# Six groups of the gate half's product between index scores, bias lines stored in pieces between weight loads, first attention's weights exchanged over two steps

**Trace summary.** How to read it: one execution, slowest core, us unless ns; L and a number is a source line. 1 busy time by engine, 2 the same in 40 slices (tenths; PEclk the granted TensorE clock), 3 DMA queues, 4 the chain that set the end, 5 groups by cost and what they waited for, 6 DMA issues and landing times.

```text
span 2518.9 us, 34099 instructions
## 1 busy us (share of the span) xinstructions
PE 2410.1 (96%) x11680; PEld 1986.5 (79%) x11680; DVE 1704.6 (68%) x2859; ACT 1182.7 (47%) x2025; POOL 1466.0 (58%) x813
## 2 busy tenths in 40 slices
PE   7899999998999999999999999989999999999997
PEld 5689888776777878888778887878777888778886
DVE  5469998676776596555666577167787565666676
ACT  5442633565664374444333336255666444433331
POOL 2111578555554139887678642456636888577951
PEclk9999999999999999999999999989999999999999
DMA  5390544833545624554644444657563545754343
GB/s 147 67 133 26 126 105 140 249 101 91 164 128 184 222 68 142 162 158 146 242 167 153 149 130 138 167 131 180 143 187 104 160 137 165 248 184 147 105 142 133
DMA packets 330515, 369.63 MB, mean 147 GB/s; under 512 B 14002, under 2 KB 229586, under 8 KB 328324
## 3 DMA queue, kind: packets, MB, share of 16 engines
q1 hardware_dynamic: 321748, 351.96, 47.9%
q10 hardware_dynamic: 8352, 15.21, 2.1%
q0 software_dynamic: 272, 0.62, 0.1%
HBM read 237.18 MB, written 130.55 MB: 146 GB/s over the span
## 4 chain that ended last, share of the span: by engine, by line
PE 66%; DVE 6%; ACT 4%; issue 3%; DMA 1%; POOL 1%; SPq 0%; DVEq 0%; ACTq 0%; POOLq 0%
PE ps L470 62%; PE ps L2764 2%; PE ps L2843 1%; DMA h_operand_raw<-h_operand_scratch 1%; ACT junk L1390 1%; DVE acc L1960 1%; ACT logits L1707 1%; PE ps L2773 1%; DVE acc L1979 1%; DVE logits L2276 1%; DVE probs_T L2311 1%; ACT probs_T L1732 1%; DVE xn_T L2063 1%; PE ps L2853 1%; ACT xn_T L1426 0%
## 5 line engine op out<-in xcount | busy, mean ns | idle before, releaser
L470 PE MATMUL ps<-xn_T,w_split 128*128 128x512 f32 (+1 forms) x2928 | 677.8, 390 | 3.6 <-ACT x_sums L1434 2.9
L470 PEld LDWEIGHTS ps<-xn_T,w_split 128*128 128x128 f32 (+1 forms) x2928 | 547.1, 187 | 121.9 <-DVE xn_T L2063 2.6
L470 PE MATMUL ps<-w_operand,h_operand 128*128 128x512 f32 x2016 | 462.5, 391 | 14.3 <-DVE acc L2545 7.5
L470 PEld LDWEIGHTS ps<-w_operand,h_operand 128*128 128x128 f32 x2016 | 380.0, 189 | 96.9 <-issue 13.3
L425 POOL TENSOR_TENSOR w_split<-w_raw,w_split 128x1024 fp32r<-128x1024 f32 x74 | 185.4, 2516 | 455.4 <-ACT w_split L418 455.0
L1304 POOL TENSOR_TENSOR w_split<-w_raw,w_split 128x512 fp32r<-128x512 f32 x168 | 244.3, 1467 | 102.2 <-ACT w_split L1824 100.8
L470 PE MATMUL ps<-x_sums_high,w_split 128*128 128x512 f32 x896 | 284.9, 389 | 0.0
L1336 POOL TENSOR_TENSOR w_operand<-w_block,w_operand 128x2048 fp32r<-128x2048 f32 x42 | 208.5, 4965 | 110.2 <-ACT w_operand L1844 110.2
L2547 DVE TENSOR_TENSOR acc<-acc,ps 128x512 f32<-128x512 f32 x288 | 185.5, 680 | 127.1 <-PE ps L470 126.6
L1831 ACT ACTIVATE h_operand<-h_operand_raw 128x2048 fp32r<-128x2048 f32 (+1 forms) x56 | 95.3, 1701 | 265.3 <-DMA h_operand_raw<-h_operand_scratch 265.3
L2477 DVE TENSOR_TENSOR h_operand<-h_operand_raw,h_operand 128x2048 fp32r<-128x2048 f32 (+1 forms) x56 | 168.0, 3000 | 56.9 <-ACT h_operand L1831 56.6
(11 more groups left out here) (284 smaller groups left out, 4257.1 us busy)
## 6 DMA issues: line engine op xcount, KB each, us to landing
h_operand_raw<-h_operand_scratch SPq DMA_DIRECT2D x42, 1024.0 KB, 5.3
w_raw<-in_w SPq DMA_DIRECT2D x72, 512.0 KB, 8.1
w_block<-in_w SPq DMA_DIRECT2D x48, 512.0 KB, 6.0
q_scratch<-q_split SPq DMA_DIRECT2D x128, 128.0 KB, 2.6
cat_scratch<-attn_out_split SPq DMA_DIRECT2D x128, 128.0 KB, 2.6
w_raw<-in_w_in SPq DMA_DIRECT2D x30, 512.0 KB, 5.0
q_tile<-q_scratch ACTq DMA_DIRECT2D x58, 256.0 KB, 2.7
unit_tile<-cat_scratch SPq DMA_DIRECT2D x56, 256.0 KB, 4.2
```

Of the source, the lines that this page charges most:

```text
L470: return nc.tensor.matmul(out_ap, stat, mov, start=start, stop=stop)
```

**Timings so far.**

| | us |
|---|---|
| median of 3 launches | 2513.18 (2508.08 to 2513.30) |
| the profiled launch, its time | 2521.1 |
| the profiled launch, its span | 2518.9 |
| TensorE busy in the span | 2410.1 (96%) |
| VectorE busy | 1704.6 (68%) |
| GpSimd busy | 1466.0 (58%) |
| ScalarE busy | 1182.7 (47%) |
| TensorE's share of the chain that ended last | 66% |
| index scores, from the span's start | about 105 to 152 |
| gate half's product | about 152 to 245 |
| first attention | about 453 to 800 |

**Reference program.**

```python
proj = xn @ w_in
a_u, a_v, b_q, b_k, b_v, i_q, i_k, i_w = jnp.split(proj, splits, axis=-1)
# A: gate. v = layer_norm(gelu(a_v)); per group g: sv = w_s[g] @ v + b_s; a_out = gelu(a_u) * sv
# B: index scores choose 256 keys for each row
sc = jax.nn.relu(jnp.einsum('bthd,bsd->bths', iqb, ik))
score = jnp.einsum('bth,bths->bts', iwb, sc)
vals, sel = lax.top_k(jnp.where(admissible, score, -jnp.inf), 256)
logits = q . k[sel] * HEAD_DIM ** -0.5 + rel_bias[rel_bucket(sel - tpos)]
b_out = softmax(logits) @ v[sel]
mix = jnp.concatenate([a_out, b_out], axis=-1) @ w_out
```

**Change tried.**

- Six of the eight token tiles of the gate half's first column pair are computed between index scores: twelve halves of 12 matmuls each, behind the scores 9, 13, 17, 20, ... 44. ScalarE applies Gelu to each finished tile between two ReLUs. For this the Gelu output has another layout in memory, whose first column pair does not share space with the ReLU buffers.
- The bias lines lie in other space than VectorE's counting flags. They go to memory in eight pieces, each behind a weight load, not in two; VectorE no longer waits for them before its counting, and the gains' loads do.
- Fills of the first attention: step (0, 0) has two, the steps (1, 5), (1, 6) and (3, 7) have none (before: (1, 4) had two, (1, 5), (3, 0) and (3, 7) none). The first exchange of weights is spread over (1, 5) and (1, 6).

```diff
 
 SCORES = [(b + e, h) for b in range(2, NB, 2) for h in range(IDX_HEADS) for e in range(2)]
 
+AV_HALF = {n: divmod(k, 2) for k, n in enumerate((9, 13, 17, 20, 23, 26, 29, 32, 35, 38, 41, 44))}
+AV_TAKE = {n + 1: t for n, (t, half) in AV_HALF.items() if half}
+
 KEYS0 = [b + 1 for b in range(NB)]
 WIDTH1 = [P if b == 0 else P + CHUNK for b in range(NB)]
 STEP1 = [(2 * kv + e, b) for kv in range(2) for b in range(NB) for e in range(2)]
...
     steps, k = {}, 2
     for i in range(HG):
         for b in range(NB):
-            n = 2 if (i, b) == (1, 4) else 0 if (i, b) in ((1, 5), (3, 0), (3, 7)) else 1
+            n = 2 if (i, b) == (0, 0) else 0 if (i, b) in ((1, 5), (1, 6), (3, 7)) else 1
             steps[i, b] = list(range(k, k + n))
             k += n
     return steps
 
 
-SWAP_HIGH = {(1, 4, "end"): [4], (1, 5, 5): [5], (1, 5, "end"): [6], (1, 6, 5): [7],
+SWAP_HIGH = {(1, 5, 5): [4], (1, 5, "end"): [5], (1, 6, 5): [6], (1, 6, 6): [7],
              (3, 6, 5): [8], (3, 6, 6): [9], (3, 7, "end"): [10, 11]}
-SWAP_LOW = {(1, 5): ([4, 5], [6]), (1, 6): ([7], []), (3, 7): ([8, 9], [10, 11])}
+SWAP_LOW = {(1, 6): ([4, 5], [6]), (1, 7): ([7], []), (3, 7): ([8, 9], [10, 11])}
 FILL = fill_steps()
 
 
...
     wsT = at("w_s_T", [P, 2, GROUPS, P], F32R, D0 + 78 * K)
     oh = at("onehot", [32, 2, REL_SPAN], F32, D0 + 4 * K)
     flag = at("sel_flag", [P, 2, 1024], U8, D0 + 86 * K)
-    lines = at("bias_lines", [48, REL_SPAN], F32, D0 + 86 * K)
+    lines = at("bias_lines", [48, REL_SPAN], F32, 0)
     qraw = at("q_raw", [P, 2, 512], F32, D0 + 18 * K)
     q2eo = at("q_split", [P, 2, 2, 512], F32R, D0 + 22 * K)
-    gv = at("gelu_v", [P, NB, D], F32, D0 + 30 * K)
+    gv = at("gelu_v", [P, 4, 3, NB, 128], F32, D0 + 30 * K)
     bs2 = at("b_s_split", [33, T], F32R, D0 + 26 * K)
-    vln = at("v_ln_split", [P, 2, NB, P], F32R, D0 + 62 * K)
-    gu = at("gate_u", [P, T], F32, D0 + 70 * K)
+    vln = at("v_ln_split", [P, 2, 3, NB, P], F32R, D0 + 38 * K)
+    gu = at("gate_u", [P, T], F32, D0 + 62 * K)
     svs = at("sv_sb", [P, T], F32, D0 + 74 * K)
     aohl = at("a_out_split", [P, 2, T], F32R, D0 + 18 * K)
     q_first = at("q_tile_first", [P, 4, 2, 4, P], F32R, XT0)
...
         return aohl_7 if g == 7 else aohl_6 if g == 6 else aohl
 
     def v_ln(g):
-        return vln_7 if g == 7 else vln
+        return vln_7 if g == 7 else vln[:, :, 0]
+
+    def v_block(cp):
+
+        return gv[:, (cp + 3) % 4, 0:2].rearrange("p a b m -> p (a b m)").rearrange("p (t c) -> p t c", t=NB)
+
+    def v_group(g):
+
+        return v_block(g // 2)[:, :, (g % 2) * P:(g % 2 + 1) * P]
+
+    def v_rows(t):
+
+        return gv[:, :, t // 4, 2 * (t % 4):2 * (t % 4) + 2, :]
 
     def gate_in(g):
         return gu_7 if g == 7 else gu
...
         sp.wait_ge(a_free, A_Q)
         sp.dma_start(k2d, k2st[:].bitcast(F32)).then_inc(kv_sp, 16)
         sp.dma_start(vd, vhl[:].bitcast(F32)).then_inc(kv_sp, 16)
-        for l in range(2):
-            sp.dma_start(lined[l], lines[32 * l:32 * l + HEADS, :].unsqueeze(1).to_broadcast([HEADS, P, REL_SPAN])).then_inc(line_sp, 16)
-        sp.wait_ge(ws_ok, 1)
-        for g in range(4):
-            load_gain(g)
         sp.wait_ge(kv_sp, 32)
         for r in (0, 32):
             sp.dma_start(bsraw[r:r + 1, :], b_s).then_inc(oh_bs_ld, 16)
         for n in range(T_AV + 4, T_Q + 4):
             load_tile(sp, n, tile_src(n))
+            l, h = 1 - (n - T_AV - 4) // 4, 4 * ((n - T_AV) % 4)
+            r = 32 * l + h
+            sp.dma_start(lined[l, h:h + 4], lines[r:r + 4, :].unsqueeze(1).to_broadcast([4, P, REL_SPAN])).then_inc(line_sp, 16)
+        sp.wait_ge(ws_ok, 1)
+        sp.wait_ge(line_sp, 128)
+        for g in range(4):
+            load_gain(g)
         for m in range(8):
             load_tile(sp, T_Q + 4 + m, tile_src(T_Q + 4 + m))
             for f in (2 * m, 2 * m + 1):
...
             if g == GROUPS - 3:
                 sp.wait_ge(a_full, A_U + 14)
                 sp.wait_ge(kv_sp, 32)
-                sp.wait_ge(line_sp, 32)
+                sp.wait_ge(line_sp, 128)
                 sp.dma_start(bias[:, 0:4], toeplitz(1, 0, 4)).then_inc(at_ld0, 16)
                 sp.dma_start(k2[:].bitcast(F32), k2d).then_inc(o_sp[0], 16)
                 sp.dma_start(v2[:].bitcast(F32), vd).then_inc(o_sp[1], 16)
...
             act.wait_ge(a_full, f + 1)
             nc.scalar.activation(wsT[:, 0, 4 * k:4 * k + 4, :], ps[:, f % 4, :].rearrange("p (g t) -> p g t", g=4), ACT.Copy).then_inc(a_hi, 1)
 
+        def take_value(cp, t):
+
+            f = B_AV + 8 * cp + t
+            act.wait_ge(b_full, f + 1)
+            nc.scalar.activation(v_block(cp)[:, t, :], ps[:, 4 + f % 4, 0:256], ACT.Gelu,
+                                 accum_out=gsum[:, t, cp:cp + 1]).then_inc(b_free, 1)
+
         for n in range(len(SCORES)):
             b = SCORES[n][0]
             w = (b + 1) * P
...
                 act.wait_ge(rl_used, n - 1)
             nc.scalar.activation(rl[:, d, 0:w], ps[:, 2 * d:2 * d + 2, :].rearrange("p a n -> p (a n)")[:, 0:w],
                                  ACT.Relu).then_inc(sc_free, 1)
+            if n in AV_TAKE:
+                act.wait_ge(kv_sp, 32)
+                take_value(0, AV_TAKE[n])
 
         act.wait_ge(rl_used, len(SCORES))
         for cp in range(4):
             split_hi(act, T_AV + 2 * cp + LOOK)
             for t in range(NB):
-                f = B_AV + 8 * cp + t
-                act.wait_ge(b_full, f + 1)
-                nc.scalar.activation(gv[:, t, cp * 256:(cp + 1) * 256], ps[:, 4 + f % 4, 0:256], ACT.Gelu,
-                                     accum_out=gsum[:, t, cp:cp + 1]).then_inc(b_free, 1)
+                if cp or t >= len(AV_TAKE):
+                    take_value(cp, t)
             split_hi(act, T_AV + 2 * cp + 1 + LOOK)
         act.wait_ge(ln_mu, 1)
         act.wait_ge(kv_sp, 32)
         for t in range(NB):
-            link(nc.scalar.activation(gu[:], gv[:, t, :], ACT.Square, bias=negmu[:, t:t + 1], accum_out=sqv[:, t:t + 1]))
+            link(nc.scalar.activation(gu[:].rearrange("p (a b m) -> p a b m", a=4, b=2), v_rows(t), ACT.Square, bias=negmu[:, t:t + 1], accum_out=sqv[:, t:t + 1]))
         nc.scalar.activation(sdv[:], sqv[:], ACT.Sqrt, scale=1.0 / D, bias=epst[:, 0:1]).then_inc(ln_sq, 1)
 
         for m in range(8):
...
             nc.scalar.activation(rec[:, g % 2, :], ps[:, 4 + (X0[g] + g + KEYS0[b]) % 2, :], ACT.Copy).then_inc(d_free, 1)
             for j in todo:
                 exps(g + 1, j)
+            if g == 0:
+                act.wait_ge(ao_lo, GROUPS - 1)
             if g + 5 < HG * NB:
                 load_q(act, qst, g + 5, g + 5)
             if not more:
...
             dve.wait_ge(tk, n)
             nc.vector.tensor_scalar(row(b), row(b), MASKED, None, ALU.mult, ALU.add, accum_out=unused).then_inc(mask_ok, 1)
 
-        dve.wait_ge(line_sp, 32)
         dve.wait_ge(v_ch, chain[0])
         bounds = tick(nc.vector.memset(bound[:], 0))
         for bit in range(31, -1, -1):
...
                 bounds = tick(nc.vector.scalar_tensor_tensor(bound[:], bound[:], 1 << (bit - 1), turn[:], ALU.bitwise_xor, ALU.bitwise_xor))
             else:
                 bounds = tick(nc.vector.tensor_tensor(bound[:], bound[:], turn[:], ALU.bitwise_xor))
-            if bit == 18:
+            if bit == 16:
                 normalizer()
         dve.wait_ge(b_free, B_AV + 32)
         tick(nc.vector.memset(ps[:, 6:8, :], 0.0))
...
                 probs_low(g, st)
                 if j is not None:
                     near(g + 1, j)
-                if st == 2 and len(fills) == 2:
+                if len(fills) == 2:
                     take_fill(fills[0])
             for j in todo:
                 far(g + 1, j)
...
                 pe.wait_ge(sc_free, n - 1)
             last = qk(iq2[:, h, b * P:(b + 1) * P], ik2, (b + 1) * P, n % 2)
             last.then_inc(sc_full, 1)
+            if n in AV_HALF:
+                t, half = AV_HALF[n]
+                gate_value(pe, 0, t, 4 * half, 4 * half + 4)
         pe.wait_ge(sc_free, len(SCORES))
 
         for cp in range(4):
-            n = T_AV + 2 * cp
-            pe.wait_ge(w_lo, n + 2)
-            s = n % 4
             for t in range(NB):
-                f = B_AV + 8 * cp + t
-                if f >= 4:
-                    pe.wait_ge(b_free, f - 3)
-                o = ps[:, 4 + f % 4, 0:256].rearrange("p (a m) -> p a m", a=2)
-                for kt in range(KT):
-                    xh = xt[:, t // 4, 0, kt, (t % 4) * P:(t % 4 + 1) * P]
-                    xl = xt[:, t // 4, 1, kt, (t % 4) * P:(t % 4 + 1) * P]
-                    wh = whl[:, s:s + 2, 0, kt * P:(kt + 1) * P]
-                    wl = whl[:, s:s + 2, 1, kt * P:(kt + 1) * P]
-                    mm(o, xh, wh, kt == 0, False)
-                    mm(o, xh, wl, False, False)
-                    last = mm(o, xl, wh, False, kt == KT - 1)
-                last.then_inc(b_full, 1)
```

(32 more changed lines are left out.)

**After the run.** Change in run time: +3.2%.

The changed kernel took 2592.05 us (median of 4 launches, 2588.81 to 2595.52) against 2512.07 us for the kernel before on the same chip: a ratio of 1.0316, 95% interval 1.0303 to 1.0329, so 80 us slower. The forecast was 2499 us.

A forecast was written before the change was run, and what follows sets the result against it. It took VectorE and the ring of two to pace the index scores, with TensorE busy without a gap behind them. Savings of 8 us (groups) and 6 us (exchange) made 2513 less 14, 2499 us, range 2491 to 2508.

The forecast's parts named there:

- the store's term in the sum: Bias lines with their own space: the bisection, waiting 20.54 us, starts sooner, but TensorE doesn't wait for its end; counted nothing.
- strongest way to the slow side: Halves delay the scores' ring, winning nothing of 17.3 us; pieces hold up weights and gains some 10 us: 2520 us; slower 0.04.
- The groups between the scores: Index scores: 17.3 us of gate half's matmuls moved in, about 11 us free, scores end 7 to 10 us later; net 8 saved.
- The exchange of weights: First attention: waits of 2.76, 2.67, 1.09 us and lower clock should go; two steps idle some 2 us each; net 6 saved.
- What left the gate half's product: Behind the index scores TensorE is busy without a gap, so the 17.3 us moved out of this product leaves the path.

**Why the prediction was wrong.**

**The main cause: the store of the bias lines in pieces of four rows runs on a quarter of the DMA engines, and the weight tiles stand behind it in the same queue.** A piece moved 25 GB/s at a DMA share of 0.23 to 0.25, where the whole stores of 16 rows had moved 97 at 0.93. A weight tile came each 24 to 29 us, TensorE stood still for 71.9 us in waits behind late tiles that the kernel before did not have, and the kernel took 80 us more (2592.05 against 2512.07). With the eight pieces cut as 16 rows by 32 copies, in the same places and of the same bytes, the kernel took 2516.68 us against 2517.33 before; with this part of the change alone it took 2590.07. The Trainium skill has the rule, in DMA: Bandwidth & Descriptors, section "Why a DMA increments its semaphore by 16 and not by 1": such a copy uses the largest number of engines, up to 16, that divides the size of the slowest dimension of both sides. The traces agree: shares of about 0.23, 0.46 and 0.93 for 4, 8 and 16 rows, and at most 4, 8 and 16 packets under way at one time.

**The step that failed** is the store's term in the sum. The prediction counted nothing for the store in pieces, and in its strongest way to the slow side it gave some 10 us to weights and gains held up behind it in the queue. The way was the right one and its size wrong. It gave no working for the 10 us and no rate for a piece. The trace of before held a rate for 16 rows outermost only: at 97 GB/s a piece of 768 KB would take about 8 us, at the measured 25 it is over 30. The eight pieces and the tiles between them held the queue from 110 to 339 us, in a stretch where TensorE wants a tile about every 11.5 us (eight tiles in the 92.2 us of the gate half's product before).

**The groups between the scores: right in kind, half the size.** Forecast: 17.3 us moved, scores 7 to 10 us longer, 8 us saved. Read where the pieces don't disturb (the run with pieces of 16 rows), from the start of the scores to the start of the query product: 140.3 us before (104.33 to 244.63), 136.35 after (101.49 to 237.84), so 4 us saved. The gate half's product behind the scores fell by the 17.3 us, from 92.25 to 74.98; but the scores grew from 48.05 to 61.37 us, by 13.3. TensorE's timeline of that run, a period of six scores and two halves:

```profile
126.99 1.60 PE L485 MATMUL ps<-w_split,xn_T 128*128 128x256 f32 x12
128.43 2.50 PE L485 MATMUL ps<-ik_split,iq_split 128*128 128x512 f32 x12
130.77 1.64 PE L485 MATMUL ps<-w_split,xn_T 128*128 128x256 f32 x12
132.24 1.49 PE L485 MATMUL ps<-ik_split,iq_split 128*128 128x512 f32 x8
134.00 1.00 PE L485 MATMUL ps<-ik_split,iq_split 128*128 128x512 f32 x4 [0.27 <-ACT relu_scores L1587]
134.84 1.36 PE L485 MATMUL ps<-w_split,xn_T 128*128 128x256 f32 x10
```

A half takes 1.44 us from start to start (126.99 to 128.43), as forecast. Three scores of 640, 768 and 640 columns, two products each, take 2.34 us (128.43 to 130.77), where the rate of the gate half's 256-column matmuls makes 1.92 of their 4,096 columns: the scores cost TensorE more than their columns at that rate. What makes the difference is not shown. So the slack was smaller than reckoned. TensorE's waits for a ReLU from 100 to 450 us, in the kernel before and then in this run, say how small:

```profile
PE ps L470 <- ACT relu_scores L1563: 8.1, 20, 1.2
```

```profile
PE ps L485 <- ACT relu_scores L1587: 4.7, 9, 1.4
```

Of the 48.05 us, 8.1 were idle; the prediction took the products for 31.7 us of work in 47.4, but they filled about 40. It counted about 11 us as free and 8 as saved. The 3.4 us by which these waits fell are most of the 4 saved. The period is 7.85 us; six such scores took 5.87 before (121.37 to 127.24). Of 2.9 us moved, 2.0 came back. The first Gelu also brings ScalarE's table load of 1.28 us in among the ReLUs, and TensorE waited 1.37 us there.

**The exchange of weights: the waits moved, none was saved.** Forecast: 6.5 us of waits and some 3 us of lower clock go, two steps idle 4 us in short gaps. In the run with pieces of 16 rows:

```profile
613.28 0.94 PE L485 MATMUL ps<-w_split,unit_tile 128*128 128x512 f32 x3 [0.92 <-POOL w_split L440]
...
615.53 0.98 PE L485 MATMUL ps<-w_split,unit_tile 128*128 128x512 f32 x3 [0.26 <-POOL w_split L440]
...
623.68 1.65 PE L485 MATMUL ps<-w_split,unit_tile 128*128 128x512 f32 x3 [5.15 <-POOL w_split L440]
```

The wait for the two fills of one step, 2.76 us before, is gone (one of 1.29 us came where the step with two fills stands now), but the third tile's low part made TensorE wait 5.15 us, more than any wait of before in the first attention. The three waits for low parts shown here are 6.33 us together, where the three that the prediction wanted gone were 6.52. The clock still falls behind the longest: 0.66 from 624 to 632 us. GpSimd's timeline says why the third came so late:

```profile
610.76 4.71 POOL L440 TENSOR_TENSOR w_split<-w_raw,w_split 128x1024 fp32r<-128x1024 f32 x2
615.54 0.61 POOL L1276 COPY attn_out_low<-attn_out 64x512 f32<-64x512 f32 x1
618.62 1.26 POOL L1279 TENSOR_TENSOR attn_out<-attn_out,attn_out_split 64x512 f32<-64x512 f32 x1 [2.48 <-ACT attn_out_split L1741]
619.96 1.25 POOL L1281 TENSOR_TENSOR attn_out_split<-attn_out,attn_out_low 64x512 fp32r<-64x512 f32 x1
621.29 2.34 POOL L440 TENSOR_TENSOR w_split<-w_raw,w_split 128x1024 fp32r<-128x1024 f32 x1
```

Two low parts are made in a row; the third stands behind the output of a step in GpSimd's order and starts at 621.29, 5.8 us after they end. ScalarE had its high part ready at about 610. TensorE's named waits in the first attention are 22.6 us (20.5 before), and it runs 349.3 us from the last bias matmul of the gate to the output product behind it (348.1 before). No run moved this low part. The step that failed was that the waits should go: the prediction looked at the number of steps and not at the place of the low part in GpSimd's order. The same order stood in the trace of before, where the third low part also follows the output of a step, and was the wait of 2.67 us:

```profile
616.91 1.27 POOL L1264 TENSOR_TENSOR attn_out_split<-attn_out,attn_out_low 64x512 fp32r<-64x512 f32 x1
618.26 2.35 POOL L425 TENSOR_TENSOR w_split<-w_raw,w_split 128x1024 fp32r<-128x1024 f32 x1
```

**What held.** What left the gate half's product left its stage whole, 17.3 us. VectorE's counting started sooner, at 164.58 us (pieces of 16 rows) and not 174.49, and TensorE's list of waits shows no gain from it. Without the slow pieces the sum, from one trace of each kernel, is 4.0 saved, less 1.2 in the attention and 0.7 in the query and gate stages, about 2 us; the medians moved by 0.7 us (pieces of 16 rows, no difference clear of noise) and 2.7 us (whole stores ahead of the weights), where 14 were forecast.

**What to carry to other kernels.**

When a transfer is cut into pieces, look at the outermost size of each piece, not at its bytes: 4 rows outermost ran at a quarter of the rate of 16, and cutting the copies in place of the rows kept the full rate. Ask what stands behind each piece in its queue, and what stands behind the engine that waits for it: here a tile needed later held up a Gelu needed now. Before counting a wait as gone, find the last producer in the order of its own engine; and take the slack of a stage from the times of its own matmuls, from start to start, not from columns at another shape's rate. The idle time of that stage bounds what can be hidden in it: here 8.1 us, for 17.3 us of work.

**What the runs showed of the hardware.**

The store of the bias lines moved about 6 GB/s for each engine in use, with 4 rows outermost (25 GB/s on 4 engines) as with 16 (97 on 16), in packets of 1,536 bytes that took 0.22 to 0.23 us each. SyncE's issue of one transfer behind a piece of 4 rows took up to 16.5 us, and behind the two whole stores of before one took 37.6, so a long transfer also keeps the issuer from the next. And a long wait costs more than itself: the granted clock was 0.50 to 0.54 in the slices in which TensorE stood still, that is its level of 1.2 GHz; behind the wait of 27.39 us the next 96 matmuls took 13.2 us (257.99 to 271.21), where 96 at the 0.12 us of the kernel before would be 11.5. That is part of the 8 us of the slowdown (80 less 71.9) that the waits themselves do not make up.
